# Making the low part of the turned x on POOL, from a copy in SBUF

**Profiler page.** How to read it: one execution, slowest core, us unless ns; L and a number is a source line. 1 busy time by engine, 2 the same in 40 slices (tenths; PEclk the granted TensorE clock), 3 DMA queues, 4 the chain that set the end, 5 groups by cost and what they waited for, 6 DMA issues and landing times. The chain is left out here.

```text
span 3131.1 us, 43966 instructions
## 1 busy us (share of the span) xinstructions
PE 2771.4 (89%) x14384; PEld 2170.7 (69%) x14385; DVE 1582.9 (51%) x2940; ACT 1037.8 (33%) x1875; POOL 405.5 (13%) x346
## 2 busy tenths in 40 slices
PE   4859999999599999999999599669999999999960
PEld 1447778888477778988999488556676667677740
DVE  1452322111488887665666355585645465532517
ACT  2141111111366665444444344212222222222224
POOL 0001111000000000000000000012333333233320
PEclk9979999999799999999999799869999999999985
DMA  8512223322623332332310444438777686865648
GB/s 294 201 55 88 88 94 108 108 100 84 176 82 90 106 82 71 91 84 71 94 38 7 145 148 141 161 128 322 296 259 284 246 324 241 335 213 177 211 169 361
DMA packets 133426, 498.57 MB, mean 159 GB/s; under 512 B 18748, under 2 KB 35164, under 8 KB 119712
## 3 DMA queue, kind: packets, MB, share of 16 engines
q1 hardware_dynamic: 110000, 406.35, 37.7%
q0 software_dynamic: 21168, 81.96, 7.3%
q10 hardware_dynamic: 2112, 8.39, 0.7%
HBM read 396.42 MB, written 100.22 MB: 159 GB/s over the span
## 5 line engine op out<-in xcount | busy, mean ns | idle before, releaser
L425 PE MATMUL prj_acc<-h_hi,prj_w_hi 128*128 128x512 f32 x800 | 329.8, 412 | 39.6 <-DVE prj_w_lo L602 29.9
L1660 PE MATMUL ex_yp<-ex_w_down_raw,ex_hidT 128*128 128x512 f32 x752 | 338.2, 592 | 1.3 <-ACT ex_hidT L1715 1.3
L425 PE MATMUL prj_acc<-h_hi,prj_w_lo 128*128 128x512 f32 x800 | 314.1, 393 | 0.0
L425 PE MATMUL prj_acc<-h_lo,prj_w_hi 128*128 128x512 f32 x800 | 313.4, 392 | 0.0
L1755 DVE CAST ex_w_gate_hi<-ex_w_gate_raw 128x2048 fp32r<-128x2048 f32 x64 | 78.3, 1224 | 437.4 <-PE ex_gp L1631 336.9
L884 PEld LDWEIGHTS fox_value<-unit_v,fox_probT 128*128 128x128 f32 x2176 | 271.4, 192 | 16.6 <-ACT fox_probT L914 6.1
L884 PE MATMUL fox_value<-unit_v,fox_probT 128*128 128x64 f32 x2176 | 276.4, 271 | 3.2 <-ACT fox_probT L914 2.6
L1660 PEld LDWEIGHTS ex_yp<-ex_w_down_raw,ex_hidT 128*128 128x128 f32 x752 | 139.1, 190 | 141.1 <-issue 137.0
L425 PEld LDWEIGHTS prj_acc<-h_hi,prj_w_hi 128*128 128x128 f32 x800 | 151.6, 189 | 78.6 <-DVE prj_w_lo L602 30.1
L904 ACT ACTIVATE fox_prob<-fox_prob,fox_low 128x128 f32<-128x128 f32 (+15 forms) x128 | 153.6, 1200 | 113.9 <-DVE fox_low L949 113.5
L904 ACT ACTIVATE diff_prob<-diff_prob,diff_low 128x128 f32<-128x128 f32 (+15 forms) x128 | 153.9, 1202 | 83.9 <-DVE diff_prob L953 82.6
(11 more groups left out here) (271 smaller groups left out, 5525.6 us busy)
## 6 DMA issues: line engine op xcount, KB each, us to landing
ex_w_gate_raw<-in_w_gate SPq DMA_DIRECT2D x32, 2048.0 KB, 9.6
ex_w_up_raw<-in_w_up SPq DMA_DIRECT2D x32, 2048.0 KB, 11.0
ex_w_down_raw<-in_w_down SPq DMA_DIRECT2D x32, 2048.0 KB, 10.1
mod_w_ada<-in_w_ada SPq DMA_DIRECT2D x12, 2048.0 KB, 7.9
prj_w_raw<-in_w_in POOLq DMA_DIRECT2D x24, 512.0 KB, 4.5
unit_q_hi<-q_hi_d SPq DMA_DIRECT2D x32, 384.0 KB, 4.9
unit_q_lo<-q_lo_d SPq DMA_DIRECT2D x32, 384.0 KB, 5.2
mod_xs<-in_x ACTq DMA_DIRECT2D x4, 2048.0 KB, 11.7
```

The lines of the kernel that those rows point to most:

```text
L425: mm = pe.matmul(bank, a_[:, k, :], b_[:, k, rhs_cols], start=(k == 0 and a_ is w_hi[w] and b_ is h_hi), stop=(k == KT - 1 and a_ is w_lo[w]))
L1660: mm = pe.matmul(yp[half][:, :], hidT[:, k, :], t.raw["w_down"][:, at], start=(k == 0), stop=(k == FT - 1))
```

**Timings so far.**

| what | value |
| --- | --- |
| time, median of 3 runs | 3136.31 us (3133.86 to 3137.19) |
| the profiled execution: its own time, and its span | 3132.75 us, 3131.1 us |
| granted TensorE clock, mean | 0.948 |
| TensorE busy (matmuls) | 2771.4 us, 89% of the span |
| VectorE busy | 1582.9 us, 51% |
| ScalarE busy | 1037.8 us, 33% |
| POOL (GpSimd) busy | 405.5 us, 13% |

**Reference program.**

```python
M = T * TOP_K_IN_GROUP                      # 2048 positions, 2 experts each
...
n_blocks = -(-M // MOE_BLOCK) + N_EXPERTS   # blocks of 128 rows, each of one expert
...
def expert_block(args):
    xb, e = args
    a = xb @ w_gate[e]                      # [128, 1024] @ [1024, 512]
    u = xb @ w_up[e]
    return (jax.nn.silu(a) * u) @ w_down[e]  # [128, 512] @ [512, 1024]
```

**Patch.** The turned x is copied out of PSUM twice in ScalarE, once as the high part in fp32r and once whole in float32, into a new tile in SBUF. POOL subtracts the high part from the whole copy, in two halves of 128x512, between the product of the hidden values and the next fetch. The two products of TensorE with minus the identity and the copies of the low part by ScalarE are gone. TensorE may overwrite the banks once the whole copy is made, and starts the gate product once POOL has made both halves of the low part. The turning itself is written as plain transposes.

```diff
...
         hid = p.sb("hid", [P, F])
         hidT = p.sb("hidT", [P, FT, P])
         y = p.sb("y", [P, D])
-        minus = p.sb("minus_ident", [P, P], F32R)
+        xT = p.sb("xT_full", [P, KT, P])
         w_hi = {n: p.sb(f"{n}_hi", [P, PIECE], F32R) for n in SPLIT}
         w_lo = {n: p.sb(f"{n}_lo", [P, PIECE], F32R) for n in SPLIT}
         xtp = [p.ps(f"ext{i}", [P, BANK]) for i in range(2)]
...
         up = p.ps("up", [P, F])
         hp = p.ps("hp", [P, F])
         yp = [p.ps(f"yp{i}", [P, BANK]) for i in range(2)]
-        names = ("hold ids_ready rows_ready gathered x_turned x_hi x_rest x_lo minus_made gate_product up_product gate_activated "
+        names = ("hold ids_ready rows_ready gathered x_turned x_hi x_copied x_lo gate_product up_product gate_activated "
                  "up_copied hidden hidden_turned hidden_copied down_half down_product y_copied y_stored").split()
         s = {n: p.sem("e_" + n) for n in names}
         s_hi = {n: p.sem(f"e_{n}_hi") for n in SPLIT}
...
                     pool.indirect_dma_start(out=xg[:, :], out_offset=None, in_=t.h2,
                                             in_offset=bass.IndirectOffsetOnAxis(ap=ids[:, 0:1], axis=0)).then_inc(s["gathered"], 16)
 
+                def x_rest(g):
+
+                    for h in range(2):
+                        pool.wait_ge(s["x_hi"], 2 * g + h + 1)
+                        pool.wait_ge(s["x_copied"], 2 * g + h + 1)
+                        cols = slice(h * TPB, (h + 1) * TPB)
+                        pool.tensor_tensor(xT_lo[:, cols, :].rearrange("p b n -> p (b n)"), xT[:, cols, :].rearrange("p b n -> p (b n)"),
+                                           xT_hi[:, cols, :].rearrange("p b n -> p (b n)").bitcast(F32), ALU.subtract).then_inc(s["x_lo"], 1)
+
                 def multiply(g):
                     pool.wait_ge(s["gate_activated"], g + 1)
                     pool.wait_ge(s["up_copied"], g + 1)
...
                                             in_=y[:, :], in_offset=None).then_inc(s["y_stored"], 16)
 
                 fetch(0)
+                x_rest(0)
                 fetch(1)
                 multiply(0)
+                x_rest(1)
                 fetch(2)
                 total = total_blocks(pool)
                 with pool.Fori(1, total) as g:
                     multiply(g)
+                    x_rest(g + 1)
                     fetch(g + 2)
                     send(g - 1)
                 send(last_block(pool))
...
             def _(pe):
                 def turn(g):
                     pe.wait_ge(s["gathered"], 16 * g + 16)
-                    pe.wait_ge(s["x_lo"], 2 * g)
+                    pe.wait_ge(s["x_copied"], 2 * g)
                     for h in range(2):
                         for j in range(TPB):
 
-                            mm = pe.matmul(xtp[h][:, j * P:(j + 1) * P], xg[:, h * TPB + j::KT], t.ident, start=(j == 0), stop=(j == TPB - 1),
-                                           is_transpose=True)
+                            mm = pe.transpose(xtp[h][:, j * P:(j + 1) * P], xg[:, h * TPB + j::KT], t.ident)
                         mm.then_inc(s["x_turned"], 1)
-
-                def x_rest(g):
-                    for h in range(2):
-                        pe.wait_ge(s["x_hi"], 2 * g + h + 1)
-                        pe.matmul(xtp[h][:, :], minus[:, :], xT_hi[:, h * TPB:(h + 1) * TPB, :].rearrange("p b n -> p (b n)"),
-                                  start=False, stop=True, skip_group_check=True).then_inc(s["x_rest"], 1)
 
                 def ready_for(g):
                     return [pe.value_load(t.ready[0:1, c, bass.ds(g, 1)], min_val=1, max_val=CHUNKS * (EXPERTS + 1))
...
                     else:
                         mm.then_inc(s["down_half"], 1)
 
-                pe.wait_ge(s["minus_made"], 1)
                 turn(0)
-                x_rest(0)
                 ready = ready_for(0)
                 gate_product(0, ready)
                 up_product(0, ready)
                 turn(1)
-                x_rest(1)
                 total = total_blocks(pe)
                 with pe.Fori(1, total) as g:
                     ready = ready_for(g)
...
                     up_product(g, ready)
                     turn(g + 1)
                     down_product(g - 1, 0, loads)
-                    x_rest(g + 1)
                     down_product(g - 1, 1, loads)
                 end = last_block(pe)
                 loads = down_ready(end)
...
                         act.wait_ge(s["x_turned"], 2 * g + h + 1)
                         act.wait_ge(s["up_product"], g)
                         act.activation(wide(xT_hi, h), xtp[h][:, :], ACT.Copy).then_inc(s["x_hi"], 1)
-                    for h in range(2):
-                        act.wait_ge(s["x_rest"], 2 * g + h + 1)
-                        act.activation(wide(xT_lo, h), xtp[h][:, :], ACT.Copy).then_inc(s["x_lo"], 1)
+                        act.wait_ge(s["x_lo"], 2 * g)
+                        act.activation(wide(xT, h), xtp[h][:, :], ACT.Copy).then_inc(s["x_copied"], 1)
 
                 def activate(g):
                     act.wait_ge(s["gate_product"], g + 1)
...
                         act.wait_ge(s["down_product" if h else "down_half"], g + 1)
                         act.activation(y[:, h * BANK:(h + 1) * BANK], yp[h][:, :], ACT.Copy).then_inc(s["y_copied"], 1)
 
-                act.activation(minus[:, :], t.ident, ACT.Copy, scale=-1.0).then_inc(s["minus_made"], 1)
                 split_x(0)
                 activate(0)
                 copy_up(0)
```

**After the run.** Run time went up by 2.1%.

The changed kernel takes 3198.54 us (median of 4 runs, 3196.0 to 3205.1), the kernel before 3135.09 us (4 runs): 1.0207 times as long, 95% interval 1.0188 to 1.0225, which is 63 us slower. That it is slower is clear; whether by more than 2%, the interval leaves open. In the profiled executions the first rows of x are turned at 2079.4 us, and at 2074.7 us before, so 5 us are behind already there. POOL's first copy of the row numbers starts as much later (2073.91 against 2069.02 us), before anything that the change touches has run, and why is not shown. The rest of the loss lies in the experts.

What follows compares the result with a forecast made beforehand. TensorE bounds the experts stage; of 41 us, 20 quiet blocks keep 17 us, 27 busy blocks lose 7 us and late experts 4 us: 6 us net, 3130 us, range 3104 to 3146 us.

Steps and rivals of the forecast that it cites:

- who is behind POOL's added work: Experts stage: two POOL subtractions before the next fetch delay TensorE's low part and VectorE; TensorE's waits elsewhere are small.
- The corrections of TensorE: Experts stage, down product: taking out the two correction products saves 0.87 us a block, 41 us over 47 blocks.
- POOL and VectorE take turns: Blocks where VectorE splits weights: the second subtraction ends near 2300.2, TensorE waits 1.1 us, the block loses 0.2 us more.
- What the low part and the split cost together: Experts stage: 27 of 47 blocks lose 0.2 to 0.3 us (7 us), a few late experts 4 us together.
- The way to the other side that it named: Weight splits: VectorE, delayed twice, holds up already late weights, 2.4 us for some ten experts, 3150 us; slower 0.21.

**Why the prediction was wrong.**

It forecast 3130 us, a gain of 6 us, and the kernel took 3198.54 us, 63 us more than before.

**The main cause.** The two subtractions stand ahead of the fetch in POOL's order of work. They push the gather of the block after next back until it is issued beside a reload of 2 MB of weights (in a busy block it landed 0.6 us after that reload, 12.2 us after its issue, and 6.6 us after its issue in the kernel before), and TensorE finds the rows not there: 51 us more of waiting in 25 waits, and about 16 us of work lost to the halved clock behind nine of them. With the fetch moved ahead of the product of the hidden values, into a second buffer for the rows, and every subtraction left on POOL, the changed kernel took 3134.83 us; the same early fetch gave the kernel before only 7 us (3127.89 us). With two idle subtractions put in front of the fetch and nothing else changed, the kernel before took 3206.49 us.

**The step that failed: who is behind POOL's added work.** The prediction said that a matmul taken out shortens a block if nothing else takes its place as the last to arrive, and put the wait for the gathered rows at nothing, without a reason. It followed the subtractions to two receivers, the low part that TensorE wants and the casts of VectorE, and let the fetch that comes next in the same queue go without a deadline, though it said that they stand ahead of it. In the kernel before, the gather was issued 14.5 us ahead of its use (2296.30 to 2310.79) and took a median of 6.4 us to land. That left 8 us, more than the delay of 5.5 us. Two things used it up together: the gather started 9.5 us after the product and not 4.0, and the landing itself rose to a median of 11.6 us.

**The corrections of TensorE: right in kind, too large.** Taking them out was priced at 0.87 us a block, 41 us. With the subtractions all but left out the kernel took 3113.02 us, 22 us less than the kernel before, and its usual turn of the loop 19.14 us against 19.62, which is 0.48 us a block. The interval that was read ran from the start of the first correction to the start of the next down product and held 0.40 us of a matmul of the down product as well.

**POOL and VectorE take turns: right, with the wait behind it priced too high.** In a block in which VectorE splits weights the second subtraction was expected to end 14.0 us after VectorE's split began; in the changed kernel it ended 13.6 us after (2308.24 to 2321.88). A pair of subtractions takes 5.53 us in such a block and 2.48 us in a quiet one. The gate product then began at once, at 2321.93. TensorE was forecast to wait 1.1 us for it, and such a block to be 0.2 to 0.3 us slower on balance; with the early fetch such a turn took 19.5 us, 0.4 us more than a quiet one and 0.1 us less than before.

**What the low part and the split cost together.** With the early fetch in both kernels the change costs 6.9 us (3134.83 against 3127.89 us). But from the first product of the hidden values to the last the two take the same, 907.3 and 908.0 us; the difference in the traces lies ahead of that. So in the loop the late low parts and the weights that are split later give back what the corrections save, some 21 us: set against the kernel before with the early fetch, less 0.48 us a turn, 15 turns cost nothing, 27 cost 0.4 to 1.1 us and four behind late weights 1.8 us. The prediction had set 35 us on these (41 us of gain less the 6 us that it forecast). Both sums were too large and by a similar amount, so it is partly luck that its net of 6 us was near the nothing that is measured without the late gather. How the 21 us divide between the low part and the split is not shown. In the changed kernel itself the loop, from the first product to the last, takes 59.6 us longer than before: 51 us of waits for the gather and 16 us of clock, less 22 us of corrections, make 45 us, and about 14 us are left for the low part and the split.

**The way to the other side that it named: not this.** It feared that VectorE, delayed twice in each split, passes the delay on to late weights. VectorE did finish later (a split took 17.1 us, 2308.24 to 2325.29, against 15.0 us), but the waits of TensorE's matmuls for the up weights went from 5.5 to 6.4 us and those for the gate weights from 3.5 to 0.4 us.

**What to carry to other kernels.**

Work added to an engine that runs in order delays all that stands behind it in its queue, and a DMA issue among it has a deadline that no row of busy time shows: compare the time of its issue plus its landing with the time of its use, and take the landing from a stretch in which the other transfers run. Where such an engine both computes and issues loads, give the load a second buffer and put the issue ahead of the computation; here that was worth 64 us to the changed kernel, and with it the gather could take a median of 9.1 us to land without a wait in the loop. And price a removed matmul by the pitch before and after the place, not by the distance between its start and the next row.

**What the runs showed of the hardware.**

- The time from issue to landing of the same gather of 128 rows of 4 KB depends on what else is in flight: a median of 4.7 us with the subtractions all but left out, 6.4 us in the kernel before, 11.6 us in the changed one (issues between 2100 and 3000 us). The order of the two issues goes with it: a gather whose issue ended 2.2 us ahead of a reload of 2 MB was there after 6.6 us, one whose issue ended 0.9 us behind the start of the reload's after 12.2 us, 0.6 us later than the reload itself. That the gather is served only with that reload is read from this, not shown by a run of its own.
- POOL's issue of the gather lasts 1.02 us when VectorE is quiet and 2.36 us when it begins inside a subtraction of VectorE with both inputs in SBUF (2323.00 to 2325.29): it ends 0.89 us after that instruction. The Trainium skill, "SBUF — State Buffer", section "Who interferes with whom", has a VectorE instruction with two inputs in SBUF hold up those of GpSimd that read SBUF; the trace agrees for this issue, whose row numbers lie in SBUF.
- An idle stretch of 3.1 us of TensorE was followed by some 3 us at a granted clock of 0.50. So a wait for a transfer in a stage that TensorE bounds is to be counted with the slow work behind it: 51 us of waits brought 16 us of it, behind nine of the 25 waits.
